# Reordering the vector and scalar queues of a hybrid attention mixer, with one weight split moved to GpSimd

## The diff under test

The mixer's queues are reordered. On DVE the low part of `nsa_c` is made before the factors, then come `away(0)`, `away(1)`, `right(0)`, `left(0)` and `right(1)`, all ahead of the loop; the low part of `w_out1` leaves DVE and becomes two instructions of 1536 columns on POOL, behind `left(1)`. Inside the loop DVE's pieces are placed anew. On ACT `decays(0)` and `decays(1)` move between the last copies of queries, the high part of `w_out1` moves behind the copies of the compressed keys, and in each step `copy_weights(k-1)` comes before the exponentials `weights(k)`. PE's and SP's queues are not edited. POOL's powers stay behind the new instructions.

```diff
-        by_pool = 4 if (name, i) == ("ffn_b", 0) else 0
+        by_pool = {("ffn_b", 0): 4, ("w_out1", 0): 2}.get((name, i), 0)
...
             act_split(first["nsa_c"])
-            decays(0)
             act.wait_ge(mix_tile, 22)
             nc.scalar.activation(keys[:, 1, :], psum[7][:, 0:SEQ], ACTF.Copy, scale=1.0).then_inc(nsa_copied, 1)
             for j in range(4):
                 if j == 3:
-                    act_split(first["w_out1"])
+                    decays(1)
                 if j == 2:
                     act.wait_ge(hid_summed, 1)
                     nc.scalar.activation(hidT.rearrange("p a j n -> p (a j n)"), psum[3][:, 0:4 * N_CMP],
                                          ACTF.Gelu_apprx_tanh).then_inc(gelu_made, 1)
+                    decays(0)
...
                                  ACTF.Copy).then_inc(cmp_copied, 1)
-            decays(1)
+            act_split(first["w_out1"])
...
                 if k == STEPS:
                     act_split(first["w_out1"] + 1, 0, 1)
-                if k >= 2:
+                if k >= STEPS:
                     value_hi(k - 2)
-                if k == 1:
-                    copy_cross(k)
-                if k < STEPS:
-                    weights(k)
-                if 1 < k < STEPS and k % 2:
+                if k < STEPS and k % 2:
                     copy_cross(k)
                 if k >= 2:
                     output_hi(k - 2)
...
                     keep_output(k - 1)
                     copy_weights(k - 1)
                 if k < STEPS:
+                    weights(k)
+                if 1 <= k < STEPS - 1:
+                    value_hi(k - 1)
+                if k < STEPS:
                     scale_weights(k)
-                if k == 1:
+                if k == 2:
                     decays(2)
                 elif k == 4:
                     decays(3)
...
+            dve_split(first["nsa_c"])
             away(0)
-            dve_split(first["nsa_c"])
+            away(1)
             right(0)
             left(0)
-            away(1)
-            dve_split(first["w_out1"])
+            right(1)
...
             for k in range(STEPS + 2):
-                if k >= 2:
-                    mean_square(k - 2)
                 if k < STEPS:
                     weights(k)
+                    mask_levels(k)
+                elif k == STEPS:
+                    dve_split(first["w_out1"] + 1, 0, 1)
+                    value_lo(k - 2)
+                else:
+                    dve_split(first["w_out1"] + 1, 1)
+                    value_lo(k - 2)
+                if 1 <= k <= STEPS:
+                    mean_square(k - 1)
                 if k >= 2:
-                    gate_output(k - 2)
-                if k == STEPS:
-                    dve_split(first["w_out1"] + 1, 0, 1)
-                elif k == STEPS + 1:
-                    dve_split(first["w_out1"] + 1, 1)
-                if k >= 2:
-                    value_lo(k - 2)
-
-                if k == 2:
+                    output_lo(k - 2)
+                if k == 0:
+                    scale_gate()
+                elif k == 1:
+                    away_levels(2, range(5))
+                elif k == 2:
+                    away_levels(2, range(5, 7))
+                    away_across(2)
+                    away_levels(3, range(2))
+                elif k == 3:
                     right(2)
-                elif k == 3:
                     left(2)
-                    away_levels(3, range(2))
                 elif k == 4:
                     away_levels(3, range(2, 7))
                     away_across(3)
...
-                if k < STEPS:
-                    mask_levels(k)
-                if k == 0:
-                    right(1)
-                elif k == 1:
-                    scale_gate()
-                if k >= 2:
-                    output_lo(k - 2)
+                if 1 <= k <= STEPS:
+                    gate_output(k - 1)
                 if k < STEPS:
                     gated_weights(k)
-                if k == 1:
-                    away(2)
+                if 1 <= k < STEPS - 1:
+                    value_lo(k - 1)
...
             left(1)
+            split_lo_pool(first["w_out1"])
```

## The computation

```
parts = h @ w_in                          # queries, keys, values, gates, hq, hf, hi, hg
o_nsa = nsa_group(...)                    # 8 heads: compressed, selected and window attention, gated
o_hg  = hgrn2_group(hq, hf, hi, hg, ...)  # 4 heads of gated linear recurrence with decays
h = h + concatenate([o_nsa, o_hg]) @ w_out
```

## Where the time went without the edit

| | |
|---|---|
| median of three runs | 1678.5 us |
| the profiled execution's own time | 1678.49 us |
| its span (1.3 us lie around it) | 1677.2 us |
| PE busy | 98% of the span |
| DVE, ACT, POOL busy | 71%, 52%, 3% |
| mean granted TensorE clock | 0.994 of full |

### One profiled run, no edit

How to read it: one execution, slowest core, us unless ns; L and a number is a source line. 1 busy time by engine, 2 the same in 40 slices (tenths; PEclk the granted TensorE clock), 3 DMA queues, 4 the chain that set the end, 5 groups by cost and what they waited for, 6 DMA issues and landing times.

```text
span 1677.2 us, 24153 instructions
## 1 busy us (share of the span) xinstructions
PE 1640.7 (98%) x9644; PEld 1425.4 (85%) x9644; DVE 1189.8 (71%) x1991; ACT 878.0 (52%) x1521; POOL 51.2 (3%) x87
## 2 busy tenths in 40 slices
PE   8999999999999999999999999999999999999997
PEld 7888899778888888889888888888888998888886
DVE  6766658957666776675877676786667887676777
ACT  5544456755444444455755444655444666454445
POOL 0000000001000000001210000000000000000000
PEclk9999999999999999999999999999999999999999
DMA  9545356034555455545345555545554443565541
GB/s 368 193 186 190 137 188 240 5 135 176 188 188 189 176 204 190 194 160 223 141 171 204 192 193 180 216 184 188 188 189 182 151 145 126 198 222 189 189 163 50
DMA packets 32111, 301.54 MB, mean 180 GB/s; under 512 B 3824, under 2 KB 4352, under 8 KB 6016
## 3 DMA queue, kind: packets, MB, share of 16 engines
q1 hardware_dynamic: 32000, 300.01, 48.6%
HBM read 298.93 MB, written 1.06 MB: 179 GB/s over the span
## 4 chain that ended last, share of the span: by engine, by line
PE 87%; DVE 7%; ACT 3%; issue 1%; POOL 0%; DMA 0%; SPq 0%; DVEq 0%; ACTq 0%
PE bank L477 28%; PE bank L467 27%; PE bank L466 12%; PE bank L456 9%; PE bank L469 2%; DVE w_lo L429 1%; PE bank L507 1%; PE bank L2087 1%; PE bank L580 1%; DVE x L848 1%; PE bank L581 1%; PE bank L605 1%; PE bank L2089 1%; PE bank L584 1%; PE bank L1684 1%
## 5 line engine op out<-in xcount | busy, mean ns | idle before, releaser
L429 DVE TENSOR_TENSOR w_lo<-w_raw,w_hi 128x1024 fp32r<-128x1024 f32 (+4 forms) x539 | 586.9, 1139 | 190.8 <-ACT w_hi L422 190.3
L467 PE MATMUL bank<-xT,w_hi 128*128 128x512 f32 x1920 | 673.8, 396 | 0.3 <-DVE w_lo L429 0.3
L422 ACT ACTIVATE w_hi<-w_raw 128x1024 fp32r<-128x1024 f32 (+5 forms) x543 | 500.3, 981 | 98.0 <-PE bank L477 82.1
L466 PE MATMUL bank<-xT,w_lo 128*128 128x256 f32 x1680 | 468.4, 279 | 0.0
L467 PEld LDWEIGHTS bank<-xT,w_hi 128*128 128x128 f32 x1920 | 351.6, 188 | 69.9 <-DVE w_lo L429 0.5
L466 PEld LDWEIGHTS bank<-xT,w_lo 128*128 128x128 f32 x1680 | 316.7, 189 | 10.4
L795 ACT ACTIVATE ff_silu<-ff_silu 128x256 f32<-128x256 f32 x124 | 51.9, 418 | 387.8 <-DVE ff_silu L948 387.8
L477 PE MATMUL bank<-w_hi,hT_hi 128*128 128x512 f32 x480 | 187.5, 391 | 0.0
L477 PE MATMUL bank<-w_hi,hT_lo 128*128 128x512 f32 x480 | 186.8, 389 | 0.0
L477 PE MATMUL bank<-w_lo,hT_hi 128*128 128x512 f32 x480 | 186.8, 389 | 0.0
L948 DVE TENSOR_REDUCE ff_silu<-bank 128x256 f32<-128x512 f32 x124 | 85.7, 691 | 101.7 <-PE bank L467 100.6
(11 more groups left out here) (398 smaller groups left out, 2170.4 us busy)
## 6 DMA issues: line engine op xcount, KB each, us to landing
w_raw<-in_ffn_a SPq DMA_DIRECT2D x22, 1536.0 KB, 6.6
w_raw<-in_ffn_b SPq DMA_DIRECT2D x22, 1536.0 KB, 6.4
w_raw<-in_ffn_c SPq DMA_DIRECT2D x22, 1536.0 KB, 6.5
w_raw<-in_ffn_d SPq DMA_DIRECT2D x22, 1536.0 KB, 6.6
w_raw<-in_ffn_e SPq DMA_DIRECT2D x22, 1536.0 KB, 6.5
w_raw<-in_ffn_f SPq DMA_DIRECT2D x22, 1536.0 KB, 6.4
gains<-in_gains SPq DMA_DIRECT2D x11, 1024.0 KB, 5.0
w_raw<-in_mla_up SPq DMA_DIRECT2D x8, 1280.0 KB, 5.8
```

The source lines that it names most:

```text
L422: nc.scalar.activation(hi, src, ACTF.Copy).then_inc(w_hi_made, 1)
L429: nc.vector.tensor_tensor(lo, src, hi.bitcast(F32), ALU.subtract).then_inc(w_lo_made, 1)
L466: nc.tensor.matmul(o[:, 0:SEQ], lo[:, c], xT[:, k, 0, :], start=False, stop=False)
L467: ins = nc.tensor.matmul(o, hi[:, c], xT[:, k, :, :], start=(k == 0), stop=(k == KD - 1))
```

## Timing with the edit

The kernel needs nearly the same time, 0.42% more.

The changed kernel took 1683.87 us (median of six, 1682.89 to 1686.4) against 1678.34 for the kernel before, so it is slower by 5.5 us. The ratio worked out over the runs is 1.0042, 95% interval 1.0031 to 1.0052, which is about 7 us. The forecast of 1686.9 had the sign and nearly the size. But one step on the way to it did not happen, and something else of the same kind took its place.

A forecast was written before the change was run, and what follows sets the result against it. PE, busy nearly everywhere, was taken as the bound, so lateness at the mixer's end delays the kernel. Terms +8.9 - 5.9 + 0.7 + 3.0 + 1.7 = +8.4 on 1678.5 gave 1686.9 us, range 1678.5 to 1691.0.

The forecast's parts named there:

- POOL and DVE together: Ahead of the loop: one DVE product slips through per POOL instruction of left(1), 0.47 us apiece, leaving five at 288.3.
- W0: Time at which DVE begins the first weights; 288.72 in the old profile, forecast 296.4.
- my first rival: POOL does not hold DVE: W0 at 287.4, 3.5 us faster, 1675.0 or 1676.7; chance 0.14, of which 0.10 faster.
- The price of a long piece: Ahead of the loop: DVE products caught by POOL's 3.5 us w_out1 instructions wait for their end, putting W0 at 296.4.
- my two bounds: How long POOL's long instructions keep DVE out: W0 at 289.7 from below, 296.0 to 296.7 from above.
- The lower bound: DVE pays only 0.27 us more for each of five products: W0 at 289.7, sum about +0.5.
- W0 to S3: First weights to PE's start of step 3 (S3): step 2 8.9 us later, 5.9 won back, S3 3.0 later.
- my second rival: DVE slips through first, scale_gate waits for POOL's second piece, gates held 2.7 us: 1678.7 or 1680.4, no difference; chance 0.12.
- R: Time at which PE begins w_out; 351.75 in the old profile.
- Copy ahead of exponentials, step 2: In step 2 head 0's weights are copied first, so the 2.65 us gap before values(0) and its half clock go.
- S3 to R: Step 3 to w_out: copy_cross behind decays makes PE wait 0.6 and 0.8 us in steps 3 and 5; +0.7.
- The end: In w_out PE waits 3.4 us for value_lo(6), not 0.4, because head 7's exponentials are late: +3.0, half clock +1.7.

The follow-up runs named there:

- experiment 9: Changed kernel with one more wait: DVE's left(0) waits until POOL has done the first product of its left(1); 1686.79 us, ratio 1.0064 to the kernel before.
- experiment 1: Changed kernel with each of POOL's two w_out1 pieces cut to 64 columns, the other 2944 columns left out; 1674.05 us, ratio 0.9984 to the kernel before.
- experiment 4: Kernel before, old order, with only w_out1's low part moved from DVE to POOL behind left(1), two pieces of 1536 columns; ratio 1.0040 to the kernel before.
- experiment 3: Changed kernel, but in step 7 ACT takes head 7's exponentials ahead of the copies of head 6's weights, as before; 1685.39 us, ratio 1.0051.
- experiment 5: Changed kernel with value_hi(6) ahead of scale_weights(7) on ACT and value_lo(6) ahead of the second chunk's low part on DVE; ratio 1.0021 to the kernel before.

## Afterwards

### Why the prediction came out as it did

*POOL and DVE together* is the step that failed. I wrote that one DVE product slips through for each POOL instruction, so that "five are left" when the long pieces begin, and put W0 at 296.4. The rate came from the earlier trace rows, where POOL was at work when DVE came. In the changed kernel DVE was already running its products, 0.20 apart and 0.28 long, when POOL's `left(1)` was released, and POOL's first product did not end for 3.20 us: thirteen DVE products began ahead of that. I had the right rule for the case in which POOL is the engine already at work, and here it was DVE: experiment 9 lets POOL begin first by a wait of 0.95 on DVE, with no other edit, and W0 lands 0.3 from the forecast (with nine products left, not five, so that the last tenths of this are chance). In the changed kernel W0 came 10.29 behind the mark, 287.33 in the old profile's time, just where my first rival had it (287.4). I had also written that with W0 by 290 the kernel is not slower. It was slower, for the long pieces, begun behind W0, still met `scale_gate` and the gate products; without them, in experiment 1, it was faster, as that rival said.

*The price of a long piece* was right: "the loser waits for the end" holds for 3.4 us as for 1.3 (3.53 and 3.50 in experiment 4), which also settles the unknown between my two bounds. (The lower bound leaves out the five products' own 0.20 each: by its own terms W0 would be 290.7, not 289.7, and the sum some 1.0 more.) The Trainium skill, "SBUF — State Buffer", section "Who interferes with whom", states that a VectorE instruction with two SBUF inputs contends with a GpSimd one that reads SBUF, that the shared ports are an exclusive lock, and that issue order decides who blocks. The traces agree where DVE meets a long piece (experiments 4 and 9). They differ where POOL meets a stream: its first product, issued at 282.49, stood while thirteen DVE products that began later went ahead.

*W0 to S3.* I had +8.9 for the start of step 2 and -5.9 for its gap and half clock. In the profile step 2 starts 24.73 behind the mark (299.67) for 20.09, +4.64; and it still lasts 11.02, not 7.95, for the half clock moved from behind its middle to its front. Together +1.79 where I had +3.0 (+3.73 and +3.76 in experiments 3 and 5, whose front has the same order and a longer half clock). The victims were those of my second rival, `scale_gate` caught, to which I gave 0.12; it priced one hold of the two, and no half clock in the loop. Experiment 1 shows what both pieces and their clock come to: 9.8 us of R.

*Copy ahead of exponentials, step 2.* Right: no gap before `values(0)`, and at full clock, in experiment 1, a step 2 of 7.95, as I had it.

*S3 to R.* +0.7 forecast, +0.34 measured (41.09 for 40.75), by the two waits foreseen, 0.39 and 0.55.

*The end.* +3.0 and +1.7 forecast; PE goes on at R + 8.87 for R + 8.8, and R to end grew by 4.37. The wait's place, size and half clock were right. Its reason was too narrow: not ACT's order alone but DVE's, too, makes head 7 late (experiment 3); the cure is at the consumer (experiment 5).

In the profile a third of the loss lies ahead of R (2.13) and two thirds behind it (4.37); the forecast's 8.4 came near the 5.5 to 7 measured in part by luck, because POOL's pieces, which did not hold the products that I named, held other DVE instructions instead.

### What to carry to other kernels

Before work is moved to GpSimd, list the VectorE instructions with two SBUF operands that will run beside it, and ask which engine will be running when the other arrives: here a late VectorE instruction waited for a whole GpSimd instruction, and a late GpSimd instruction for all of VectorE's products. So the moved work should come in short instructions (256 columns for 1536: R 6.25 earlier) and, where it can, away from products that feed PE. In a reordered pipeline, look at the last round: a result that the next engine waits for is put ahead of bulk work that nobody needs yet.

### What the runs showed of the hardware

Two streams of such instructions do not share turn by turn whoever comes: DVE's back-to-back products kept POOL's first one out for 3.20 us, while POOL's, once running, let one DVE product in between each two (experiments 4 and 9). Why the two differ was not tried. And the same wait on PE is not always followed by the same clock: behind 5.68 us half clock lasted 10.2 us in one profile and some 13.6 in two others (experiments 3 and 5), and behind 3.20 before `turn_weights(6)` in experiment 3 the granted clock stayed at 1.00. What decides this was not settled.
